# Down weights of the experts asked for on ScalarE's queue instead of SyncE's

## The chip, the cores and the metric

The kernel runs on one core of one Trainium2 chip. The metric is the device time of one execution in microseconds (us), as the median of several runs. The core has five engines that each work through an instruction list of their own: TensorE (PE, matmuls), VectorE (DVE), ScalarE (ACT), GpSimd (POOL) and SyncE (SP, which only waits and asks for transfers). Transfers between HBM and on-chip memory are carried by 16 DMA engines. An engine asks for one with a short instruction and goes on; the data lands later, and a semaphore tells of it.

## What is computed

One layer of a diffusion backbone on 640 tokens (128 of a prompt, 512 latent) of width 1024, in float32: modulation vectors, a projection, a Fourier mixer and a windowed attention, an output projection, and then a mixture of experts, which is where the change lies:

```python
h = modulate(rms_norm(x, p['norm2']), shift, scale)
idx, gates = route(xf, w_router, router_bias)          # 8 of 64 experts for each token
hb = jax.nn.silu(xb @ w_gate[e]) * (xb @ w_up[e])      # for the tokens of expert e
rows = hb @ w_down[e]
routed = segment_sum(rows * gate, token)
shared = (jax.nn.silu(xf @ ws_gate) * (xf @ ws_up)) @ ws_down
x = x + gate * (routed + shared)
```

Each expert has a gate and an up matrix (1024 x 256) and a down matrix (256 x 1024), 1 MB each. All 64 experts are read, 192 MB in all. At the end each token's eight rows are summed, added to the residual, and normalized.

## The kernel before

The first third of the time computes everything ahead of the experts. Then the routed tokens are handled in tiles of 32 rows, four tiles to a block of 128 rows, 49 blocks (0 to 48, `NQ`) in the usual case. The experts are taken in an order fixed at build time by size rank (`ORDER`); "place n" below is the n-th expert of this order, 0 to 63. An expert fills 2 to 5 tiles, so a block holds tiles of one to a few experts. `FIRST[n]` and `LAST[n]` give the first tile of place n and the last block that uses it.

Weights have five homes on the chip (`SLOTS`, `homes`). Place n uses home n % 5, so its gate and up halves (`load_gate_up`, two requests of 1 MB, lines 617 to 620) may only be asked for when the gate/up product of block `LAST[n - 5]` is done (semaphore `s_g`), and its down half (`load_down`, line 623) when the down product of that block is done (`s_y`). Before, all of these are requests of SyncE (lines 648 to 666): in its list the gate/up of place n stands ahead of the down of place n - 1, and each of them waits in turn. The number of the expert at place n comes from the routing; SyncE loads it into a register from the row `eid` ahead of the request (line 649). The first five places have requests of their own (lines 637 to 646, and line 660 for the down half of place 4).

TensorE runs a software pipeline over pairs of blocks (lines 2229 to 2246): down product of block b - 2, gate/up of b, down of b - 1, gate/up of b + 1, then transposes for what follows. Line 2181 is the gate/up product (64 matmuls a block), line 2201 the down product (32 matmuls), line 2153 the transposes of gathered token rows. A gate/up product waits for the weights of each place that begins in its block (`gate_up_in`, line 2178), a down product likewise (`down_in`, line 2197). Places 11 and 12 begin in block 7, place 59 in block 45.

ScalarE, in the same pipeline (lines 1116 to 1134), copies half of each down product out with the gates (`y_out`, line 1099, which waits for `s_y` first), computes the silu (line 1110), copies half of the transposed tokens (line 1088) and all of the transposed h (line 1092). VectorE does the other halves. GpSimd gathers token rows (line 759) and scatters result rows (line 773) with requests on a queue of its own. Behind the loop ScalarE handles blocks 44, 45 and 46 (lines 1129 to 1134; `KEPT` is 47): silu of 46, copy of down product 45, transposed tokens for 48, copy of h of 46, copy of down product 46.

Of the kernel before, what the change touches and what calls it, by code (L numbers as in the profile page):

```python
# [40 lines left out]
E = 64  # L41
# [31 lines left out]
LAST = tuple((FIRST[n] + UNITS[r] - 1) // 4 for n, r in enumerate(ORDER))  # L73
# [3 lines left out]
SLOTS = 5  # L77
RBUF = 12
NROW = NTOK * TOPK
SLOT = 6144  # L80
# [63 lines left out]
def build(nc, x_prompt, x_sample, cache_k, cache_v, c, c_ctx, w_mod, b_mod, norm1, w_in, w_fourier, sink,  # L144
# [3 lines left out]
    with ctx:  # L148
        def sb(name, shape, dt=F32):
            return ctx.enter_context(nc.sbuf_tensor(name, shape, dt))  # L150

        def sem(name):
            return ctx.enter_context(nc.semaphore(name))
# [13 lines left out]
        def view(reg, off, *dims):  # L167
            n = int(np.prod(dims))
            v = reg[:, off:off + n]
            if len(dims) == 2:  # L170
                v = v.rearrange("p (a b) -> p a b", a=dims[0])
            if len(dims) == 3:
                v = v.rearrange("p (a b c) -> p a b c", a=dims[0], b=dims[1])
            return v

        def slot(s):
            return s * SLOT
# [132 lines left out]
        eid = sb("eid", [1, E + XBLK], I32)  # L310
# [98 lines left out]
        s_eid = sem("expert_ids_ready")  # L409
        s_gu = [sem(f"gate_up_slot{i}_then_rows_in") for i in range(SLOTS)]  # L410
        s_dn = [sem(f"down_slot{i}_then_rows_in") for i in range(SLOTS)]
# [27 lines left out]
        s_y = sem("block_down_done")  # L439
# [30 lines left out]
        def arrived(eng, what, n):  # L470
# [5 lines left out]
        homes = (view(ring, slot(3), SLOT), view(ring, slot(0), SLOT), view(ring, slot(1), SLOT), view(reg_p, 0, SLOT),  # L476
                 view(ring, slot(2), SLOT))
# [7 lines left out]
        def at_least(eng, s, value):  # L485

            if not isinstance(value, int) or value > 0:
                eng.wait_ge(s, value)
# [42 lines left out]
        KEPT = NQ - 2  # L531

        def scattered(b):

            return 16 * (b // 2)

        def y_banks(b):

            return (0, 1) if b == KEPT else (5, 6)

        def xt_banks(b):

            return (5, 6) if b >= 2 and b % 2 == 0 and b < KEPT else (0, 1)
# [3 lines left out]
        wd_v = w_down.rearrange("l e (p k) n -> (l e) p (k n)", p=P)  # L547
# [7 lines left out]
        def _(sp):  # L555
# [58 lines left out]
            def rows_of(w, e):  # L614
                return w[e] if isinstance(e, int) else w[bass.ds(e, 1)].rearrange("e p n -> (e p) n")
# [6 lines left out]
            def load_down(n, e):  # L622
                sp.dma_start(homes[n % SLOTS][:, 4096:SLOT], rows_of(wd_v, e)).then_inc(s_dn[n % SLOTS], 16)
# [13 lines left out]
            e = {n: sp.value_load(eid[0:1, n:n + 1], min_val=0, max_val=E - 1) for n in range(FIXED, SLOTS)}  # L637
# [10 lines left out]
            def next_gate_up(n):  # L648
                e[n] = sp.value_load(eid[0:1, n:n + 1], min_val=0, max_val=E - 1)
                sp.wait_ge(s_g, LAST[n - SLOTS] + 1)  # L650
                load_gate_up(n, e[n])

            def next_down(n):
                sp.wait_ge(s_y, LAST[n - SLOTS] + 1)
                load_down(n, e[n])

            for n in range(SLOTS, SLOTS + 3):
                next_gate_up(n)
            sp.wait_ge(s_shd, T)
            load_down(4, e[4])  # L660
            next_down(SLOTS)
            next_down(SLOTS + 1)
            for n in range(SLOTS + 3, E):
                next_gate_up(n)
                next_down(n - 1)
            next_down(E - 1)

            sp.wait_ge(s_trip, 1)
            groups = sp.value_load(trip[0:1, 0:1], min_val=0, max_val=XGROUPS)
# [173 lines left out]
        def _(act):  # L843
# [242 lines left out]
            def xt_half(b, p, source=bank[0]):  # L1086
                act.wait_ge(s_xt, b + 1)
                act.copy(xg_t[:, p, 0:512], source[:, :]).then_inc(s_xa, 1)

            def h_t_out(cb, p):  # L1090
                act.wait_ge(s_ht, cb + 1)
                act.copy(h_t[:, p, :], bank[4][:, 0:2 * P]).then_inc(s_he, 1)  # L1092

            def y_half(cb, p, scattered, gate, source=5):
                act.wait_ge(s_y, cb + 1)

                at_least(act, s_yo[p], scattered)
                act.wait_ge(s_gc, cb + 1)
                act.activation(yb[:, p, 0:512], bank[source][:, :], ACT.Copy, scale=gate).then_inc(s_ya, 1)  # L1099
# [7 lines left out]
            def silu(b, p):  # L1107
                act.wait_ge(s_g, b + 1)
                at_least(act, s_h, b - 1)
                act.activation(sg[:, p, :], bank[2 + p][:, 0:F], ACT.Silu).then_inc(s_sg, 1)  # L1110

            def y_out(b):
                y_half(b, b % 2, scattered(b), gate_s[:, b:b + 1], y_banks(b)[0])

            act.sem_inc(s_eact, 1)
            for b in range(0, KEPT - 1, 2):
                if b == 2:
                    act.wait_ge(s_shx, T)
                if b:
                    y_out(b - 2)  # L1120
                silu(b, 0)
                if b:
                    y_out(b - 1)
                silu(b + 1, 1)
                h_t_out(b, 0)
                for n in range(b + 2, b + 4):
                    xt_half(n, n % 2, bank[xt_banks(n)[0]])
                h_t_out(b + 1, 1)
            y_out(KEPT - 3)
            silu(KEPT - 1, 0)  # L1130
            y_out(KEPT - 2)
            xt_half(KEPT + 1, 0, bank[xt_banks(KEPT + 1)[0]])
            h_t_out(KEPT - 1, 0)
            y_out(KEPT - 1)
# [1193 lines left out]
```

## Time and profile before

| | us |
|---|---|
| median of 3 runs | 1040.44 |
| lowest and highest | 1039.18 and 1041.02 |
| the profiled execution | 1041.05 |
| its span, first to last instruction | 1039.2 |

A row of busy time gives us, share of the span and number of instructions for each engine. PEclk is TensorE's granted clock, 1.00 being 2.4 GHz and 0.50 being 1.2 GHz. "DMA share" is the mean busy share of the 16 DMA engines. A wait is idle time of an engine, put down to what ended it. In the chain of waits, a DMA piece runs from the request to the landing. A "q" behind an engine's name marks its sequencer: the request, not the data. The tile `ring` holds four of the five homes, `reg_p` the fifth.

### The profile page before, as it was taken

The numbers are of one execution on the slowest core, as the hardware profiler recorded it, in microseconds if no ns is written. First come the engines' busy times: TensorE is split into PE (matmuls) and PEld (weight loads), VectorE is DVE, ScalarE is ACT, GpSimd is POOL, SyncE is SP. The second block draws the span as 40 slices with busy tenths as digits, with TensorE's granted clock in tenths as the row PEclk, the third lists the DMA queues.
The fourth block names the chain that finished last, engine by engine and source line by source line (L and its number), as shares of the span: only waits on it lengthen the run. The fifth ranks groups of instructions, "written<-read, shape, count | busy, mean of one in ns | idle before, by whom it ended". The sixth has DMA issues, their size and how long they took to land.

```text
span 1039.2 us, 17719 instructions
## 1 busy us (share of the span) xinstructions
PE 1001.7 (96%) x7077; PEld 447.0 (43%) x7077; DVE 335.5 (32%) x850; ACT 230.0 (22%) x547; POOL 161.5 (16%) x233
## 2 busy tenths in 40 slices
PE   6999999999999999999999999999999999988996
PEld 4435556565455553443333333343333333423242
DVE  1022226765236772331111111121111111212387
ACT  2131105665123230121111111121111111212111
POOL 1000010300231022112221112112211121111000
PEclk8999999999999999999999999999999999999999
DMA  9994409400100199999999999999999999998895
GB/s 323 384 340 182 162 32 241 184 2 1 61 23 38 48 412 388 391 409 424 421 419 421 420 421 415 414 420 416 413 419 411 413 395 395 422 372 327 353 409 237
DMA packets 66852, 321.62 MB, mean 309 GB/s; under 512 B 9752, under 2 KB 18608, under 8 KB 39760
## 3 DMA queue, kind: packets, MB, share of 16 engines
q1 hardware_dynamic: 50352, 272.71, 65.9%
q0 software_dynamic: 14240, 43.34, 10.6%
q10 hardware_dynamic: 2176, 4.41, 1.1%
q8 instruction: 58, 0.95, 0.4%
q14 instruction: 26, 0.21, 0.1%
HBM read 298.76 MB, written 31.39 MB: 318 GB/s over the span
## 4 chain that ended last, share of the span: by engine, by line
PE 88%; DMA 6%; DVE 2%; ACT 2%; issue 1%; SPq 0%; DVEq 0%; ACTq 0%
PE bank L2181 30%; PE bank L2201 15%; PE bank L1943 7%; PE bank L1742 6%; DMA ring<-in_w_up 4%; PE bank L1726 4%; PE bank L2153 4%; PE bank L2037 3%; PE bank L2300 3%; PE bank L1970 2%; PE bank L2050 2%; PE bank L2291 2%; PE bank L2043 2%; PE bank L1956 2%; PE bank L1791 1%
## 5 line engine op out<-in xcount | busy, mean ns | idle before, releaser
L2181 PE MATMUL bank<-ring,reg_h 128*32 128x512 f32 x2448 | 334.0, 596 | 7.4 <-DMA ring<-in_w_up 3.7
L2181 PEld LDWEIGHTS bank<-ring,reg_h 128*32 128x32 f32 x2448 | 98.7, 111 | 192.4 <-issue 192.3
L2201 PE MATMUL bank<-ring,reg_y 128*32 128x512 f32 x1224 | 170.5, 594 | 2.9 <-ACT reg_y L1092 2.0
L2181 PE MATMUL bank<-reg_p,reg_h 128*32 128x512 f32 x688 | 142.2, 597 | 0.0
L1572 DVE TENSOR_TENSOR reg_h<-reg_p,bank 128x256 f32<-128x256 f32 x49 | 20.6, 421 | 322.5 <-ACT reg_p L1110 302.9
L1110 ACT ACTIVATE reg_p<-bank 128x256 f32<-128x256 f32 x49 | 18.8, 384 | 311.0 <-PE bank L2181 311.0
L773 POOL DMA_INDIRECT expert_rows<-reg_y,rowc x47 | 47.2, 1004 | 239.6 <-DVE reg_y L1557 229.2
L2201 PEld LDWEIGHTS bank<-ring,reg_y 128*32 128x32 f32 x1224 | 46.5, 110 | 83.8 <-issue 79.1
L1557 DVE TENSOR_SCALAR reg_y<-bank,reg_p 128x512 f32<-128x512 f32 x49 | 36.8, 751 | 131.0 <-PE bank L2201 131.0
L2201 PE MATMUL bank<-reg_p,reg_y 128*32 128x512 f32 x344 | 72.3, 593 | 0.0
L1943 PE MATMUL bank<-ring,reg_h 128*128 128x512 f32 x160 | 70.3, 594 | 0.0
L1099 ACT ACTIVATE reg_y<-bank,reg_p 128x512 f32<-128x512 f32 x49 | 33.7, 688 | 151.1 <-PE bank L2201 147.4
L1742 PE MATMUL bank<-ring,reg_h 128*128 128x384 f32 (+2 forms) x192 | 63.2, 487 | 0.0
L2181 PEld LDWEIGHTS bank<-reg_p,reg_h 128*32 128x32 f32 x688 | 38.7, 111 | 46.5 <-issue 46.5
L759 POOL DMA_INDIRECT reg_h<-h_rows,tokc x49 | 51.2, 1045 | 39.2 <-POOL tokc L788 18.5
L2153 PE MATMUL bank<-keep,reg_h 128*128 128x128 f32 x392 | 48.5, 276 | 0.0
L2153 PEld LDWEIGHTS bank<-keep,reg_h 128*128 128x128 f32 x392 | 46.0, 192 | 2.7 <-issue 1.7
L1742 PEld LDWEIGHTS bank<-ring,reg_h 128*128 128x128 f32 x192 | 36.0, 190 | 25.7 <-issue 12.6
L1943 PEld LDWEIGHTS bank<-ring,reg_h 128*128 128x128 f32 x160 | 29.8, 190 | 34.6 <-issue 34.6
L1726 PE MATMUL bank<-ring,reg_h 128*128 128x512 f32 x96 | 43.0, 596 | 0.6 <-ACT reg_h L884 0.6
L1546 DVE COPY reg_h<-bank 128x512 f32<-128x512 f32 x49 | 33.9, 692 | 19.3 <-PE bank L2153 19.2
L1334 DVE CUSTOM_DVE_ANT_0 ring<-bank,reg_b,nsink 128x512 f32<-128x512 f32 (+2 forms) x60 | 34.5, 614 | 11.2 <-PE bank L1927 11.1
(294 smaller groups left out, 993.3 us busy)
## 6 DMA issues: line engine op xcount, KB each, us to landing
ring<-in_w_gate SPq DMA_DIRECT2D x51, 1024.0 KB
ring<-in_w_up SPq DMA_DIRECT2D x51, 1024.0 KB
ring<-in_w_down SPq DMA_DIRECT2D x51, 1024.0 KB, 20.7
ring<-in_w_mod SPq DMA_DIRECT2D x20, 1024.0 KB, 6.5
ring<-expert_rows SPq DMA_DIRECT2D x19, 1024.0 KB, 16.3
reg_p<-in_w_gate SPq DMA_DIRECT2D x13, 1024.0 KB
reg_p<-in_w_up SPq DMA_DIRECT2D x13, 1024.0 KB
reg_p<-in_w_down SPq DMA_DIRECT2D x13, 1024.0 KB
```

What stands on the lines that cost most here:

```text
L759: pool.indirect_dma_start(out=xg[:, p, :], out_offset=None, in_=h2_dram, in_offset=bass.IndirectOffsetOnAxis(ap=tokc[:, p:p + 1], axis=0), ...
L773: pool.indirect_dma_start(out=y_dram, out_offset=bass.IndirectOffsetOnAxis(ap=rowc[:, p:p + 1], axis=0), in_=yb[:, p, :], in_offset=None, ...
L1099: act.activation(yb[:, p, 0:512], bank[source][:, :], ACT.Copy, scale=gate).then_inc(s_ya, 1)
L1334: dve.tensor_tensor_reduce(prob[:, p % 3, b, 0:nk], bank[2 * (p % 2) + b][:, 0:nk], masks[:, m0:m0 + len(keys), :].rearrange("p a b -> p ( ...
L1546: dve.tensor_copy(xg_t[:, p, 512:1024], source[:, :]).then_inc(s_xb, 1)
L1557: dve.tensor_scalar(yb[:, p, 512:1024], bank[source][:, :], gate, None, ALU.mult).then_inc(s_yb, 1)
L1726: last = pe.matmul(bank[2 + 3 * t + g][:, :], h1t[:, k, t * P:(t + 1) * P], w[:, 512 * g:512 * g + 512], start=(k == 0), stop=(k == KD - 1))
L1742: last = pe.matmul(bank[4 + g % 2][:, 0:WIDTHS[g]], h1t[:, k, t * P:(t + 1) * P], win_part(k, g), start=(k == 0), stop=(k == KD - 1))
L1943: last = pe.matmul(bank[2 * (t % 2) + hf][:, :], mix_t[:, k, t * P:(t + 1) * P], w, start=(k == 0), stop=(k == KD - 1))
L2153: last = pe.transpose(bank[banks[k // 4]][:, (k % 4) * P:(k % 4 + 1) * P], v[:, k, :], ident)
L2181: last = pe.matmul(bank[2 + p][R * j:R * j + R, :], xg_t[:, p, k * P + R * j:k * P + R * j + R], w_gu(homes[n % SLOTS])[:, k], start=(k == ...
L2201: last = pe.matmul(bank[y_banks(b)[hf]][R * j:R * j + R, :], h_t[:, p, i * P + R * j:i * P + R * j + R], w_dn(homes[n % SLOTS])[:, i, 512 ...
```

## The change

SyncE asks for the gate and up halves of places 5 to 63 alone; its requests for their down halves (`next_down`) go. ScalarE asks for those instead: a new helper `next_downs(b)` stands behind each copy `y_out(b)` and, for every place n whose home is freed by block b, loads the expert's number into a register, waits for `s_y`, and asks for the down half on ScalarE's own queue with the same semaphore as before. A wait for the expert numbers (`s_eid`) stands ahead of the loop. The down halves of places 0 to 4 stay with SyncE. No product, tile or home changes.

```diff
--- before.py
+++ after.py
@@ -650,20 +650,12 @@
                 sp.wait_ge(s_g, LAST[n - SLOTS] + 1)
                 load_gate_up(n, e[n])
 
-            def next_down(n):
-                sp.wait_ge(s_y, LAST[n - SLOTS] + 1)
-                load_down(n, e[n])
-
             for n in range(SLOTS, SLOTS + 3):
                 next_gate_up(n)
             sp.wait_ge(s_shd, T)
             load_down(4, e[4])
-            next_down(SLOTS)
-            next_down(SLOTS + 1)
             for n in range(SLOTS + 3, E):
                 next_gate_up(n)
-                next_down(n - 1)
-            next_down(E - 1)
 
             sp.wait_ge(s_trip, 1)
             groups = sp.value_load(trip[0:1, 0:1], min_val=0, max_val=XGROUPS)
@@ -1112,23 +1104,36 @@
             def y_out(b):
                 y_half(b, b % 2, scattered(b), gate_s[:, b:b + 1], y_banks(b)[0])
 
+            def next_downs(b):
+                for n in range(SLOTS, E):
+                    if LAST[n - SLOTS] == b:
+                        e = act.value_load(eid[0:1, n:n + 1], min_val=0, max_val=E - 1)
+                        act.wait_ge(s_y, b + 1)
+                        act.dma_start(homes[n % SLOTS][:, 4096:SLOT], wd_v[bass.ds(e, 1)].rearrange("e p n -> (e p) n"))\
+                           .then_inc(s_dn[n % SLOTS], 16)
+
+            act.wait_ge(s_eid, 1)
             act.sem_inc(s_eact, 1)
             for b in range(0, KEPT - 1, 2):
                 if b == 2:
                     act.wait_ge(s_shx, T)
                 if b:
                     y_out(b - 2)
+                    next_downs(b - 2)
                 silu(b, 0)
                 if b:
                     y_out(b - 1)
+                    next_downs(b - 1)
                 silu(b + 1, 1)
                 h_t_out(b, 0)
                 for n in range(b + 2, b + 4):
                     xt_half(n, n % 2, bank[xt_banks(n)[0]])
                 h_t_out(b + 1, 1)
             y_out(KEPT - 3)
+            next_downs(KEPT - 3)
             silu(KEPT - 1, 0)
             y_out(KEPT - 2)
+            next_downs(KEPT - 2)
             xt_half(KEPT + 1, 0, bank[xt_banks(KEPT + 1)[0]])
             h_t_out(KEPT - 1, 0)
             y_out(KEPT - 1)
```

## Rows read from the trace of the kernel before

**Rows 1.** Which engine is full: busy time of each engine over the whole span

```profile
PE 1001.7 (96%) x7077; PEld 447.0 (43%) x7077; DVE 335.5 (32%) x850; ACT 230.0 (22%) x547; POOL 161.5 (16%) x233
```

**Rows 2.** Busy time by stretch: us, engines in turn, PEclk, DMA share, GB/s

```profile
425.00:430.00 5.00, 5.00 (x52) 1.76 (x47) 0.75 (x1) 0.69 (x1) 2.22 (x4) 1.00 0.93 343
...
600.00:650.00 50.00, 50.00 (x461) 19.12 (x457) 8.24 (x20) 7.93 (x16) 10.73 (x17) 1.00 1.01 418
926.10:929.50 3.40, 2.74 (x16) 0.88 (x20) 0.00 (x0) 0.00 (x0) 0.03 (x1) 0.50 1.03 386
```

**Rows 3.** Whom TensorE waited for, 360 to 1000 us: total, times, longest

```profile
PE bank L2181 <- DMA ring<-in_w_up: 3.7, 2, 3.3
```

**Rows 4.** The chain that ended last: start us, us, what, around TensorE's two waits

```profile
460.18 21.95 DMA ring<-in_w_up
...
901.83 24.79 DMA ring<-in_w_up
926.76 8.40 PE bank L2181 x64
...
941.21 6.87 PE bank L2181 x64
```

**Rows 5.** Transfers by tile: count, KB each, median us from issue to landing

```profile
ring<-in_w_down SPq DMA_DIRECT2D x51, 1024.0 KB, 20.7
...
reg_h<-h_rows,tokc POOLq DMA_INDIRECT x49, 10.8
...
expert_rows<-reg_y,rowc POOLq DMA_INDIRECT x47, 8.7
```

**Rows 6.** SyncE's requests in order of time: start us, us, line, what

```profile
425.13 1.95 SPq L623 DMA_DIRECT2D ring<-in_w_down  x2
...
458.66 0.33 SPq L623 DMA_DIRECT2D ring<-in_w_down  x1
459.75 0.33 SPq L619 DMA_DIRECT2D ring<-in_w_gate  x1
...
460.69 0.34 SPq L623 DMA_DIRECT2D ring<-in_w_down  x1
...
471.59 0.33 SPq L623 DMA_DIRECT2D ring<-in_w_down  x1
...
481.89 0.33 SPq L623 DMA_DIRECT2D reg_p<-in_w_down  x1
...
897.03 0.33 SPq L619 DMA_DIRECT2D reg_p<-in_w_gate  x1
...
900.32 0.33 SPq L623 DMA_DIRECT2D ring<-in_w_down  x1
901.40 0.33 SPq L619 DMA_DIRECT2D ring<-in_w_gate  x1
...
913.20 0.33 SPq L623 DMA_DIRECT2D reg_p<-in_w_down  x1
...
921.12 0.38 SPq L623 DMA_DIRECT2D ring<-in_w_down  x1
```

**Rows 7.** ScalarE in order of time: start us, us, line, what [idle before]

```profile
425.18 0.69 ACT L1099 ACTIVATE reg_y<-bank,reg_p 128x512 f32<-128x512 f32 x1 [3.70 <-issue]
...
478.46 0.39 ACT L1110 ACTIVATE reg_p<-bank 128x256 f32<-128x256 f32 x1 [6.18 <-PE bank L2181]
481.89 0.69 ACT L1099 ACTIVATE reg_y<-bank,reg_p 128x512 f32<-128x512 f32 x1 [3.05 <-PE bank L2201]
...
951.57 0.69 ACT L1099 ACTIVATE reg_y<-bank,reg_p 128x512 f32<-128x512 f32 x1 [3.05 <-PE bank L2201]
952.64 0.59 ACT L1088 COPY reg_h<-bank 128x512 f32<-128x512 f32 x1 [0.38 <-PE bank L2153]
```

**Rows 8.** Instructions on the list of expert numbers: duration ns min/median/max

```profile
L649 SPq TENSOR_LOAD <-eid x59: 263/270/285, 394.1 to 944.2; - x59
```

**Rows 9.** TensorE at the down product of block 46 [idle before]

```profile
953.55 3.64 PE L2201 MATMUL bank<-ring,reg_y 128*32 128x512 f32 x32 [0.71 <-ACT reg_y L1092]
```

## The prediction

> **What bounds the kernel now.** I read the busy line of the page first. TensorE works 1001.7 of 1039.2 us, 96%; ScalarE has 230.0 us of work and so a great deal of idle time [rows 1]. In the expert loop TensorE has no idle time at all over a 50 us stretch. The same stretch has the 16 DMA engines at a share of 1.01 and 418 GB/s [rows 2]. So two resources are full there, and the question is what either can still give. From 360 to 1000 us TensorE waited for expert weights only twice, 3.7 us in total, 3.3 us the longer time, so the other was 0.4 us, both times for an up half [rows 3]. The chain of waits shows where: one up half asked for at 460.18 took 21.95 us (it lands at 482.13), the other, asked for at 901.83, took 24.79 us (926.62) [rows 4]. After the long wait the 64 matmuls of a gate/up took 8.40 us instead of 6.87, because the granted clock was 0.50 from 926.1 to 929.5, its 1.2 GHz level [rows 2, 4]. So weights cost 0.4 + 3.3 + 1.5 = 5.2 us in all. That is the most that any better order of transfers can win.
>
> Landing times say why the weights are late. A 1 MB down load needs 1.049 MB / 418 GB/s = 2.5 us of all engines, yet its median time to landing is 20.7 us [rows 2, 5]. The remainder is queue: SyncE's requests stand behind one another, about 20 us deep. A scatter of POOL, on another queue, lands in 8.7 us and a gather in 10.8 us, in the same traffic [rows 5]. A request on another queue thus does not wait behind SyncE's backlog; it takes its share of the engines at once. TensorE waited for gate and up loads and never for a down load [rows 3]: in TensorE's order the down product of a block comes after the gate/up of the next one, so down weights have time to spare and gate/up weights have none.
>
> **What the change does, part by part.** *SyncE loses its waits for the down product.* Some gate/up requests are made earlier. Place 12 is asked for at 459.75, right behind a down request at 458.66 that had waited for a down product; place 59 at 901.40, behind one at 900.32, although place 58, whose home the same block's gate/up frees, went out at 897.03 [rows 6]. Place 59 so gains 901.4 - 897.0 = 4.4 us of request time, place 12 something like it. In a queue 20 us deep an earlier place counts only by what it passes, and on SyncE's queue only down loads could be passed, and those leave it. I put this at nothing in itself; its cover is the backlog, and if that were gone it would be worth up to 4.4 us per request.
>
> *Down loads now stand in a queue of their own.* They no longer queue behind gate/up loads but beside them, and every one asked for while a gate/up load stands in SyncE's queue goes ahead of it. I count, for the two loads that TensorE waited for, the downs that stood behind them before.
> - Place 12's up half lands at 482.13. Two downs were asked for after its gate half, at 460.69 and 471.59 [rows 6]; both now pass it: 2 x 2.5 = 5.0 us. That moves its landing past 487, and so a third, asked for at 481.89 before, comes in as well: on ScalarE it is asked for some 1.8 us later, at 483.7, with 3.4 us of place 12 left, and at half share it puts in its own 2.5 us. Together 7.5 us.
> - The first downs, at 425.13, go out while the engines are not full (share 0.93) [rows 2, 6]. On ScalarE they come behind a copy of 0.69 us that begins at 425.18 and a register load, so 1.5 us later [rows 7], and all that follows in the saturated stretch is late by that: 1.5 us.
> - Landing of place 12: 482.13 + 9.0 = 491.1. TensorE is ready at about 481.9, when ScalarE starts to copy that down product [rows 7]. Wait 9.2 us instead of 0.4: +8.8. Such an idle time drops the clock as the 3.3 us one did: +1.5 [rows 2, 4].
> - From there TensorE is 10.3 us later against the loads, and those have this much more time. Place 59: TensorE comes at 923.4 + 10.3 = 933.7. Its load, due at 926.6 + 1.5 = 928.1, is passed by the two downs of 913.20 and 921.12 [rows 6], both freed by one down product and now asked for at 913.2 + 10.3 + 1.7 = 925.2; 2.9 us of it are left and take 5.8 at half share, to 931.0. No wait there: -3.3 - 1.5 = -4.8.
>
> The price of one passing down has bounds: 0 (the engines take requests in the order in which they were made, whatever the queue) and 2.5 us (whole load goes ahead). I take 2.5, since the gathers' and scatters' 8.7 to 10.8 us against 20.7 are near to passing the whole backlog [rows 5]. With two passing downs at place 12 rather than three and none of the 1.5 us, the first wait is 5.0 and TensorE 6.1 us later after it; place 59 is then passed by both its downs, lands at 926.6 + 5.0 = 931.6, and TensorE, there at 923.4 + 6.1 = 929.5, waits 2.1 us, with or without a fall of the clock: waits and clock come to +3.0 to +4.5 instead of +5.5: the end depends little on it, because place 59 is passed whenever TensorE is early.
>
> The trace has gathers and scatters passing. The Trainium skill states it as a rule (DMA: Bandwidth & Descriptors, Queues, rings and completion order): each DMA engine goes round the queues that have work, packet by packet, and ScalarE and SyncE each own one queue on the same 16 engines. By it the passing would be whole, as in the sum above; no row here shows ScalarE's queue in such traffic.
>
> *ScalarE issues 59 loads.* One costs a register load of 0.27 us [rows 8], its checks and the issue; on SyncE the step from one request to the next with all of it takes 459.75 - 458.66 = 1.09 us [rows 6]. Their wait for the down product is one that the copy ahead has already passed. In the loop they stand between that copy and the silu, where ScalarE is idle for about 6.2 us [rows 7], so one or two of them (1.1 or 2.2 us) cost nothing. There is one place without this cover: the last two, behind the copy of block 45 at 951.57. What follows is the transposed half for block 48 at 952.64 after only 0.38 us of idle time, then the copy of h for block 46 [rows 7], and TensorE already waits 0.71 us for that before the down product of block 46 [rows 9]. There 2.2 - 0.4 = 1.8 us go onto the path. If the loop's cover were gone as well, 59 x 1.1 = 65 us would be the bill, but 6.2 us per block leave no room for that.
>
> *Sum*: +8.8 + 1.5 - 4.8 + 1.8 = +7.3 us. The profiled execution took 1041.05 us (span 1039.2 and 1.85 around it), 0.6 us over the median 1040.44. So 1041.05 + 7.3 = 1048.4 for it, and 1040.44 + 7.3 = 1047.7 us in terms of the median.
>
> **Rivals.** (1) *Faster: the order of requests decides.* If ScalarE's downs do not pass loads asked for earlier, then the earlier requests do count: place 59 goes ahead of the down of 900.32 and gains 2.5 of its 3.3 us, the clock need not fall (1.5), place 12's 0.4 goes; with 1.8 for the tail, -2.6: 1037.8 us. For it: these requests really are held back by down waits [rows 6]. Against: POOL's transfers visibly pass. It decides from the point where a down takes less than about a quarter of the engines while gate/up loads are queued.
>
> (2) *Much slower: three queues.* Gathers and scatters get a third rather than a half while downs run, and the waits come at several places. TensorE waits for no gather now, so this needs them to land much later than their 10.8 us [rows 5]. With one more 3 to 5 us wait and its clock drop on top of the sum: 1053 to 1055 us.
>
> (3) *Same: order makes no difference.* The two effects cancel (one passing down lost, one gained), and the tail's 1.8 is lost in the noise: 1040 to 1042.5 us. The engines are full either way and bytes do not change, which speaks for it; that TensorE waits for one kind of load alone speaks against it. The Trainium skill, same page, Issuing engines are not separate DMA queues, says that asking from several engines only saves the time to issue. By that rule alone 1040.4 would stay, since SyncE's issue time of 0.33 us is on no path here; I give it the chance of this rival.
>
> **How the numbers follow.** Forecast (downs pass, place 12 waits long): 0.68, with 1043 to 1051 by the bounds. Rival 1: 0.14. Rival 2: 0.08. Rival 3: 0.10. A measurement of this kernel tells about 0.2%, 2.1 us. Slower by more: 0.68 + 0.08 = 0.76; within: 0.10; faster by more: 0.14. The range leaves out most of rival 1 and the upper end of rival 2: 1039.5 to 1054.
>
> **What would show it.** In the profile after: the downs' time to landing falls from 20.7 us to under 12; TensorE's wait for an up half in the block of place 12 (about 482 us) is 5 us or more, with a low clock behind it; the one near 926 is gone or shorter; TensorE's idle time before the down product of block 46 grows from 0.71 to about 2.5 us; ScalarE's silu still starts right behind TensorE's gate/up. The forecast is wrong if downs on ScalarE's queue still take about 20 us, if the wait at 482 is under 1 us, or if the DMA engines move clearly more than 418 GB/s.

## The result, and the profile after

Before 1041.02 us, after 1047.43 us, medians of nine runs each; the ratio is 1.0052, 95% interval 1.0034 to 1.0069, which is 5.4 us (3.5 to 7.2) slower; the two medians themselves are 6.4 us apart, inside the interval. The forecast was +7.3 us and 1047.7 us. The profiled execution of the changed kernel took 1044.97 us, 2.5 us less than the median, so its gains and losses are to be read against the 1041.05 us of the profiled execution before: +3.9 us.

The page after: span, busy time of each engine, and the two queues of SyncE (q1) and ScalarE (q10) with packets, MB and share of the 16 engines.

```profile
span 1043.2 us, 17957 instructions
...
PE 1000.7 (96%) x7077; PEld 446.8 (43%) x7077; DVE 335.6 (32%) x850; ACT 230.0 (22%) x547; POOL 161.6 (15%) x233
...
q1 hardware_dynamic: 41856, 210.84, 51.3%
q10 hardware_dynamic: 10672, 66.28, 15.7%
```

The same work is done in a longer span: no engine has more to do. 66.28 MB now go over ScalarE's queue, where 4.41 MB went before.

Whom TensorE waited for from 360 to 1000 us: total, times, longest. They answer to [rows 3].

```profile
PE bank L2186 <- DMA ring<-in_w_up: 7.1, 1, 7.1
...
PE bank L2206 <- ACT reg_y L1084: 3.0, 3, 1.8
```

Two waits of 0.4 and 3.3 us for an up half have become one of 7.1 us. TensorE also waits longer for ScalarE's copy of h, up to 1.8 us, where the kernel before has:

```profile
PE bank L2201 <- ACT reg_y L1092: 2.0, 3, 0.8
```

The chain that ended last (start us, us, what), to be held against [rows 4]:

```profile
456.94 33.02 DMA ring<-in_w_up
...
490.10 8.52 PE bank L2186 x64
...
932.58 6.87 PE bank L2186 x64
...
958.90 3.64 PE bank L2206 x32
```

The up half of place 12, asked for at 456.94, takes 33.02 us instead of 21.95 and lands at 489.96; the 64 matmuls behind it take 8.52 us instead of the 6.87 of a full clock. In block 45, at 932.58, there is no wait, and 6.87 us show a full clock. The down product of block 46 starts 5.35 us later than the 953.55 of [rows 9].

Three stretches after (us, engines in turn, PEclk, DMA share, GB/s); the second is that of [rows 2]:

```profile
450.00:500.00 50.00, 42.88 (x380) 16.64 (x373) 5.98 (x15) 6.01 (x14) 7.14 (x12) 0.93 1.02 422
600.00:650.00 50.00, 50.00 (x464) 19.25 (x456) 8.22 (x20) 7.92 (x16) 10.11 (x18) 1.00 1.01 408
900.00:950.00 50.00, 50.00 (x460) 18.28 (x456) 8.24 (x20) 7.93 (x16) 9.70 (x16) 1.00 1.00 394
```

And the first and the last of them before:

```profile
450.00:500.00 50.00, 49.57 (x459) 19.61 (x452) 8.24 (x20) 7.93 (x16) 10.94 (x18) 1.00 1.01 416
900.00:950.00 50.00, 46.68 (x416) 17.61 (x412) 8.23 (x20) 7.92 (x16) 8.48 (x14) 0.97 0.90 347
```

In the first two stretches the DMA engines are as full as before (422 against 416 GB/s, 408 against 418); the second queue has brought no bandwidth. TensorE loses 6.7 us in the first stretch, with a mean clock of 0.93, and gains 3.3 us in the last.

ScalarE after (start us, us, line, what, idle before) around the requests that the forecast counted:

```profile
426.32 0.69 ACT L1091 ACTIVATE reg_y<-bank,reg_p 128x512 f32<-128x512 f32 x1 [3.71 <-issue]
427.25 1.75 ACTq L1112 DMA_DIRECT2D ring<-in_w_down  x2
...
460.49 1.41 ACTq L1112 DMA_DIRECT2D ring<-in_w_down  x2
...
473.43 0.34 ACTq L1112 DMA_DIRECT2D ring<-in_w_down  x1
...
483.72 0.34 ACTq L1112 DMA_DIRECT2D reg_p<-in_w_down  x1
```

Four downs, of places 10 to 13, are asked for between 460.49 and 483.72 while the gate/up of place 12 stands in SyncE's queue. The one of place 10 stood ahead of it before; the other three stood behind it. The first two rows show the first downs 2.1 us later than at 425.13 [rows 6], of which 1.1 us is ScalarE's copy itself, which begins at 426.32 instead of 425.18: this execution was that much behind already ahead of the first moved request.

By these rows: 1.1 us ahead of the moved requests, 7.1 - 0.4 = 6.7 for the wait in block 7, 8.52 - 6.87 = 1.65 for the clock, -3.3 and -1.5 for the wait and the clock in block 45, and 1.05 at block 46 (below) make 5.7 us, against 5.35 for the start of that down product. From there to the end the execution after took 1.4 us less than the one before, which nothing here explains.

### The profile page after: what moved, and what is told of

Read it like the earlier page. It is cut to its first block, busy times and chain, and to the rows that moved or that the text cites. A ratio compares the mean times of both kernels' runs of the same rounds, so it can differ in the third digit from the quotient of the medians.

```text
span 1043.2 us, 17957 instructions
## 1 busy us (share of the span) xinstructions
PE 1000.7 (96%) x7077; PEld 446.8 (43%) x7077; DVE 335.6 (32%) x850; ACT 230.0 (22%) x547; POOL 161.6 (15%) x233
## 3 DMA queue, kind: packets, MB, share of 16 engines
q10 hardware_dynamic: 10672, 66.28, 15.7%
## 4 chain that ended last, share of the span: by engine, by line
PE 89%; DMA 5%; DVE 2%; ACT 2%; issue 1%; SPq 0%; ACTq 0%; DVEq 0%; POOLq 0%
PE bank L2186 30%; PE bank L2206 15%; PE bank L1948 7%; PE bank L1747 6%; PE bank L1731 4%; PE bank L2158 4%; PE bank L2042 3%; DMA ring<-in_w_up 3%; PE bank L2305 3%; PE bank L1975 2%; PE bank L2055 2%; PE bank L2296 2%; PE bank L2048 2%; PE bank L1961 2%; PE bank L1796 1%
## 5 line engine op out<-in xcount | busy, mean ns | idle before, releaser
L2186 PE MATMUL bank<-ring,reg_h 128*32 128x512 f32 x2448 | 332.7, 595 | 10.7 <-DMA ring<-in_w_up 7.1
L1948 PE MATMUL bank<-ring,reg_h 128*128 128x512 f32 x160 | 70.3, 594 | 0.0
L1731 PE MATMUL bank<-ring,reg_h 128*128 128x512 f32 x96 | 45.2, 620 | 0.7 <-ACT reg_h L876 0.7
```

The costliest lines, as they stand in the source:

```text
L1731: last = pe.matmul(bank[2 + 3 * t + g][:, :], h1t[:, k, t * P:(t + 1) * P], w[:, 512 * g:512 * g + 512], start=(k == 0), stop=(k == KD - 1))
L1948: last = pe.matmul(bank[2 * (t % 2) + hf][:, :], mix_t[:, k, t * P:(t + 1) * P], w, start=(k == 0), stop=(k == KD - 1))
L2186: last = pe.matmul(bank[2 + p][R * j:R * j + R, :], xg_t[:, p, k * P + R * j:k * P + R * j + R], w_gu(homes[n % SLOTS])[:, k], start=(k == ...
```

## The experiments

Theory ("passing" in the expectations): each down load on ScalarE's queue goes ahead of gate/up loads that stand in SyncE's, and one of these, place 12, had no time to lose. Rivals: ScalarE's additional instructions delay the loop; the first downs come too late; the order of requests makes no difference in a full queue. Every kernel with some downs on ScalarE has the change with a test: the rest stay with SyncE, in their old position.

```diff
+def by_act(n):
+    return n == 12
...
+            def next_down(n):
+                if not by_act(n):
+                    sp.wait_ge(s_y, LAST[n - SLOTS] + 1)
+                    load_down(n, e[n])
...
-                    if LAST[n - SLOTS] == b:
+                    if LAST[n - SLOTS] == b and by_act(n):
```

### One, two and three downs

The first three of these kernels ran once each, so their waits are read and not their times.

**Place 12's down alone on ScalarE.**

> The kernel before, but the down of place 12 alone is asked for by ScalarE. Theory (passing): one load of 1 MB goes ahead of the gate/up of place 12, so the wait in block 7 is 0.4 + 2.5 = 2.9 us. Rival (one load of 1 MB in the other queue is spread over the time that is left and costs little): under 1 us.

TensorE's waits for weights (total, times, longest):

```profile
PE bank L2199 <- DMA ring<-in_w_up: 4.0, 1, 4.0
```

The wait in block 7 is 4.0 us. In two kernels below that change no request ahead of this load it is 1.3 us rather than 0.4, so one load costs 4.0 - 1.3 = 2.7 to 4.0 - 0.4 = 3.6 us here: more than the 2.5 us of the theory's price, far more than the rival's. The wait in block 45 is gone with it. By the rule of the Trainium skill (DMA: Bandwidth & Descriptors, Queues, rings and completion order) the engines go round the queues that have work. A load that is asked for later and still delays an earlier one agrees with that.

**Places 12 and 13**, with `n in (12, 13)`.

> The downs of places 12 and 13 on ScalarE, the others on SyncE as before. Theory (passing): the down of place 13 is asked for at about 483.7 us, when the gate/up of place 12, due at 484.6 by now, has only 0.9 us left; at half share it ends 0.9 us later: wait in block 7 of 3 to 4.5 us.

```profile
PE bank L2199 <- DMA ring<-in_w_up: 4.3, 1, 4.3
```

The second load adds 0.3 us, less than that wait varies by: it is asked for at 482.63, when place 12, which lands at 485.78, is nearly in.

**Places 11, 12 and 13**, with `n in (11, 12, 13)`, in one execution.

> The downs of places 11, 12 and 13 on ScalarE, the others on SyncE as before. Theory (passing): all three go ahead of the gate/up of place 12, the last one as far as there is time: wait in block 7 of 6 to 8 us, as much as in the changed kernel with all 59 on ScalarE (7.1), and none in block 45. Rival (the first downs on ScalarE, or all of them, make the early wait): 3 us or less.

```profile
PE bank L2199 <- DMA ring<-in_w_up: 11.7, 1, 11.7
```

And in several executions, with a second profile.

> The kernel with the downs of places 11, 12 and 13 alone on ScalarE, now timed, and with a second profile. Theory (the three loads that go ahead of place 12 make the whole loss of the changed kernel): 4 to 8 us slower than before, ratio 1.004 to 1.008, wait in block 7 of 7 to 12 us, none in block 45. Rival (the 11.7 us of its first profile were one execution's accident, and the loss needs all 59 loads): under 2 us slower.

```profile
PE bank L2199 <- DMA ring<-in_w_up: 10.7, 1, 10.7
```

11.7 and 10.7 us, (10.7 - 1.3) / 3 = 3.1 to (11.7 - 0.4) / 3 = 3.8 us for each load. The 11.7 us lie well over the 6 to 8 that were expected of the first profile. The median is 1048.28 us against 1042.19, ratio 1.0053 (1.0032 to 1.0075): three of the 59 requests cost as much as the whole change, 1.0052. The rival that ScalarE's work in the loop or all 59 loads are needed falls here.

**Places 5 to 13**, with `n <= 13`.

> ScalarE asks for the downs of places 5 to 13 alone, SyncE for those of 14 to 63 as before the change. Theory (passing): place 12 is passed by the same three downs, so the wait in block 7 is 6 to 8 us with a low clock behind it, and since TensorE is then late against everything there is no wait in block 45; the tail's 1.1 us on ScalarE is gone: 4 to 5 us slower than before, about 1046 us. Rival (the cost is spread over the loop, by ScalarE's 59 requests or by three queues): at most 1 us slower, since 50 of the 59 are back.

```profile
PE bank L2199 <- DMA ring<-in_w_up: 8.1, 1, 8.1
```

Ratio 1.0041 (1.0022 to 1.0061), 1045.66 us, with 50 of 59 downs back on SyncE: most of the loss is made in the first blocks. But the wait is 3 us shorter than with 11, 12 and 13 alone. What the two differ in is where the downs of places 5 to 10 are asked for. With these gone from SyncE's list the gate/up requests ahead of block 7 are made earlier, and the down of place 10 stands in the other queue. Which of the two gives the 3 us was not separated.

### Without the three

> As the changed kernel, but the downs of places 11, 12 and 13, the three that pass place 12, are asked for by SyncE in their old order. Theory (passing): the wait in block 7 falls from 7.1 to under 2 us; other loads are passed as in the changed kernel and without the long early wait TensorE has no time in hand, so a wait of 2 to 5 us comes up later in the loop; in all 1 to 4 us less than the changed kernel. Rival (the first downs, asked for later on ScalarE, make place 12 late): the wait in block 7 stays at 5 to 7 us.

This kernel has `n not in (11, 12, 13)`.

```profile
PE bank L2199 <- DMA ring<-in_w_up: 2.5, 1, 2.5
...
PE bank L2199 <- DMA reg_p<-in_w_up: 0.4, 1, 0.4
```

From 7.1 us to 2.5, and 0.4 us for a later load. Ratio 1.0014 (1.0005 to 1.0023), 1042.09 us: without these three, most of the 0.52% is gone, though 56 downs are on ScalarE. The expected "under 2 us" is missed: of the 6.7 us by which the early wait grew, 2.1 are not theirs. The wait of 2 to 5 us that was expected later in the loop came as 0.4 us. And in the changed kernel the three loads cost 7.1 - 2.5 = 4.6 us, 1.5 each (one profile of each kernel), less than half of what they cost with all else as before. So there is no fixed price for a load that passes; why the three cost less when the downs of places 5 to 10 are on ScalarE too is open.

**Places 14 to 63**, with `n >= 14`.

> The reverse: ScalarE asks for the downs of places 14 to 63, SyncE for those of 5 to 13 as before the change. Theory (passing): block 7 waits 0.4 us as before; later gate/up loads that land only just in time are now passed by one or two downs, so a new wait of 2 to 5 us comes up somewhere between 530 and 660 us, or the one in block 45 grows to 5 us and more; with the clock's 1.5 us and the tail's 1.1 us 3 to 6 us slower than before. Rival (only the first requests of the loop matter): no new wait, 1 us slower than before by the tail.

```profile
PE bank L2199 <- DMA ring<-in_w_up: 2.4, 2, 1.3
PE bank L2199 <- DMA reg_p<-in_w_up: 2.2, 1, 2.2
```

The 1.3 us are block 7's. Two waits are new, 1.1 us near 520 us and 2.2 us near 546 us. But the loss of 3 to 6 us did not come: ratio 1.0003 (0.9989 to 1.0018). The new waits replace the 3.3 us of block 45 and its low clock, which the expectation had left in. Time that TensorE loses early is time that later loads gain: block 45 waits neither here nor in the changed kernel. By this reading what counts is the largest delay of any load against TensorE, not the sum over loads.

### ScalarE's own cost

**The last two downs back on SyncE**, with `n < 62`.

> As the changed kernel, but the downs of places 62 and 63, the two that ScalarE asks for behind the copy of block 45, are asked for by SyncE. Theory for the tail: TensorE's idle time before the down product of block 46 goes back from 1.76 to 0.71 us, and the end with it: 1 us less than the changed kernel; the wait in block 7 stays at about 7 us. Rival (that idle time comes from the scatter or from the landing of a weight): it stays at 1.76 us.

In the changed kernel ScalarE (first fence) and TensorE at the down product of block 46 (second) look like this:

```profile
955.87 0.69 ACT L1091 ACTIVATE reg_y<-bank,reg_p 128x512 f32<-128x512 f32 x1 [3.05 <-PE bank L2206]
956.55 0.34 ACTq L1112 DMA_DIRECT2D ring<-in_w_down  x1
957.61 0.34 ACTq L1112 DMA_DIRECT2D reg_p<-in_w_down  x1
957.99 0.59 ACT L1080 COPY reg_h<-bank 128x512 f32<-128x512 f32 x1 [1.44 <-issue]
```

```profile
958.90 3.64 PE L2206 MATMUL bank<-ring,reg_y 128*32 128x512 f32 x32 [1.76 <-ACT reg_y L1084]
```

And in the experiment, TensorE at that product, and its wait for weights:

```profile
956.73 3.64 PE L2219 MATMUL bank<-ring,reg_y 128*32 128x512 f32 x32 [0.71 <-ACT reg_y L1097]
```

```profile
PE bank L2199 <- DMA ring<-in_w_up: 7.3, 1, 7.3
```

The idle time goes from 1.76 us back to 0.71, the wait in block 7 stays. So 1.05 us at this place are ScalarE's two requests. The ratio, 1.0030 (1.0017 to 1.0043), is less than the change's 1.0052, but the intervals overlap; the microsecond is shown by the rows, not by the times.

**Only the register loads on ScalarE**, all requests on SyncE as before:

```diff
+            def next_numbers(b):
+                for n in range(SLOTS, E):
+                    if LAST[n - SLOTS] == b:
+                        act.value_load(eid[0:1, n:n + 1], min_val=0, max_val=E - 1)
+                        act.wait_ge(s_y, b + 1)
...
                 if b:
                     y_out(b - 2)
+                    next_numbers(b - 2)
```

> The kernel before, with SyncE asking for everything as it did; ScalarE in addition loads the 59 expert numbers into a register at the places where the changed kernel asks for downs, and asks for nothing. It is ScalarE's share of the cost by itself, but for the issue. Theory (passing): no wait in block 7 beyond 0.4 us, block 45 as before, at most 1 us at block 46: 0 to 1 us slower than before. Rival (ScalarE's additional work delays the loop): 3 us and more slower.

```profile
PE bank L2192 <- DMA ring<-in_w_up: 4.7, 2, 3.4
...
PE bank L2212 <- ACT reg_y L1092: 2.0, 3, 0.8
```

Two waits, 1.3 us in block 7 and 3.4 in block 45, and no more than 0.8 us for ScalarE's copy of h: as before the change, but for 0.9 us in block 7. Ratio 1.0009 (0.9998 to 1.0020). The instructions have their cover. This kernel leaves out the requests themselves; in the changed kernel, with requests, ScalarE's silus wait for TensorE's gate/up product as often as in the kernel before, 45 times from 430 to 960 us:

```profile
ACT reg_p L1102 <- PE bank L2186: 286.7, 45, 15.0
```

### Other orders on SyncE's one queue

If a load that passes delays the one it passes by about 3 us, a gate/up load that itself passes a down should win about as much. Nothing of the change is needed for that.

**Two requests moved**: gate/up of place 12 ahead of the down of 10, of place 59 ahead of that of 57.

```diff
             for n in range(SLOTS + 3, E):
-                next_gate_up(n)
+                if n not in (12, 59):
+                    next_gate_up(n)
+                if n + 1 in (12, 59):
+                    next_gate_up(n + 1)
                 next_down(n - 1)
```

> The kernel before with two requests moved on SyncE: the gate/up of place 12 goes ahead of the down of place 10, that of place 59 ahead of the down of place 57; nothing on ScalarE. Theory (passing, 2.5 us for each load): the wait in block 7 is gone, the one in block 45 falls from 3.3 to about 1 us, the clock does not fall behind it; the two downs have over 15 us in hand and land 5 us later: 3 to 4 us faster than before, ratio 0.996 to 0.997. Rival (what a load wins by passing another is lost in a full queue by the next one): same as before, the waits at other places.

```profile
PE bank L2184 <- DMA ring<-in_w_up: 0.4, 1, 0.4
```

Two stretches (columns as above):

```profile
450.00:500.00 50.00, 50.00 (x460) 20.18 (x456) 8.24 (x20) 7.93 (x16) 10.49 (x18) 1.00 1.02 421
...
900.00:950.00 50.00, 49.29 (x450) 19.22 (x446) 9.44 (x24) 9.04 (x19) 9.68 (x16) 1.00 0.97 385
```

One wait of 0.4 us remains, near 644 us, and none in blocks 7 and 45; the clock stays at 1.00, where the last stretch had 0.97 before. The profiled execution is the shortest of the six, 1034.14 us. The median is 1037.61 us against 1041.87, ratio 0.9963 (0.9948 to 0.9977): 3.9 us faster than before, and faster than the changed kernel. The order in which loads stand works in both directions. The two requests also go out earlier, since they no longer wait for a down product; what that gives by itself was not separated.

**All requests in the order in which the homes come free.**

```diff
+            asks = [(2.5, 4, first_down)]
+            for n in range(SLOTS, E):
+                asks += [(2 * LAST[n - SLOTS], n, next_gate_up), (2 * LAST[n - SLOTS] + 3, n, next_down)]
+            for when, n, ask in sorted(asks, key=lambda a: a[:2]):
+                ask(n)
```

> All requests stay on SyncE's one queue, but are made in the order in which TensorE frees the homes, so no gate/up request stands behind the wait of a later-freed down. Theory (passing: a gate/up load is late by 2.5 us for each down load that goes ahead of it): the load of place 12 now goes ahead of the down of place 10 and that of place 59 ahead of the down of place 57, 2.5 us each; the wait of 0.4 us in block 7 is gone, the one of 3.3 us in block 45 is 0.8 us or less, no low clock behind it: 4 to 5 us less than before, 1036 to 1037 us. Rival (order inside a full queue makes no difference): 1041 us and both waits as before.

```profile
PE bank L2200 <- DMA ring<-in_w_down: 8.8, 1, 8.8
PE bank L2180 <- DMA ring<-in_w_up: 1.7, 1, 1.7
...
PE bank L2200 <- DMA reg_p<-in_w_down: 1.1, 1, 1.1
```

This was to be 4 to 5 us faster and is slower: ratio 1.0019 (1.0008 to 1.0031). The gate/up waits shrink to 1.7 us, but now TensorE waits 8.8 us for a down load, the one of place 60 in block 46, and 1.1 us for another. I had given downs time to spare without limit; one of them, asked for behind the last gate/up loads, has none.

**The same, with the downs of places 8 and 60 at their old place.**

```diff
+            sooner = {8: 2 * LAST[10 - SLOTS] - 0.1, 60: 2 * LAST[62 - SLOTS] - 0.1}
...
-                asks += [(2 * LAST[n - SLOTS], n, next_gate_up), (2 * LAST[n - SLOTS] + 3, n, next_down)]
+                asks += [(2 * LAST[n - SLOTS], n, next_gate_up),
+                         (sooner.get(n, 2 * LAST[n - SLOTS] + 3), n, next_down)]
```

> All requests on SyncE in the order in which the homes come free, but the downs of places 8 and 60, whose loads ended the two waits for a down there, keep their old place ahead of the gate/up of 10 and of 62. Theory (passing): those waits (1.1 and 8.8 us) go, the gate/up waits stay under 2 us in all: 3 to 5 us faster than before, ratio 0.995 to 0.997. Rival: with gate/up loads asked for sooner there is always some down that comes too late; waits for downs of 3 us and more at other blocks, no faster than before.

```profile
PE bank L2182 <- DMA ring<-in_w_up: 3.9, 2, 2.4
...
PE bank L2182 <- DMA reg_p<-in_w_up: 0.3, 1, 0.3
```

No wait for a down is left, but 4.2 us for up halves, where under 2 were expected, are. They are not in blocks 7 and 45 but near 542, 647 and 941 us, the last of them the longest. Ratio 0.9986 (0.9975 to 0.9997): 1.5 us faster than before, half of the least that was expected, and behind the version with two requests moved. Moving all requests frees the two tight loads and makes others late.

## Why the prediction was right, and where it was not

*What bounds the kernel* held: TensorE and the DMA engines stay full after the change (1.01 and 408 GB/s in the stretch of [rows 2]), and TensorE's only long wait for weights is for an up half. That downs have time to spare held for the orders of the kernels before and after; asked for in the order of freed homes, one of them kept TensorE waiting 8.8 us.

*The passing of the downs* held as a mechanism, with its place: one wait in block 7, low clock behind it, none in block 45. Its size did not. "The price of one passing down ... I take 2.5" is mis-sized: a load cost 2.7 to 3.8 us in the kernel otherwise as before, and 1.5 us in the changed kernel, where the three that were put at 7.5 us cost 4.6. The 2.5 us give a load all 16 engines; that gathers and scatters take their share meanwhile would lengthen it, which is argued and not shown. "I put this at nothing in itself", on SyncE's earlier requests, is not borne out either. With the same three downs in front, block 7 waits 10.7 to 11.7 us when SyncE's list is nearly as before, and 8.1 or 7.1 us when its early downs, or all, are gone from it; without the three it waits 0.4 to 1.3 us with the old list and 2.5 us with the new. The list without the early downs thus helps in the one case and hurts in the other, and what it is worth by itself stays open. Forecast 9.2 us of wait, measured 7.1 in the profile. The side sum for two passing downs was 0.4 us short: its own terms give +3.4 to +4.9, not +3.0 to +4.5.

*The first downs, 1.5 us late*: 427.25 against 425.13, less the 1.1 us that this execution was late anyway, is about 1.0 us. That place 12 is late by as much is not shown; without the three downs its wait is still 1.2 to 2.1 us longer than before, which would fit.

*The low clock*, +1.5 and -1.5: 8.52 us after the wait, 6.87 in block 45, as forecast.

*ScalarE's 59 loads*: no cost seen in the loop, as forecast. The tail's 1.8 us was mis-sized, 1.05 us: the first of the two requests starts at 956.55, when the copy that began at 955.87 ends, so its register load had run during the copy (the two register loads start at 955.9 and 956.9); only the second takes its full 1.06 us.

*The sum* came nearer than its terms, by luck: +7.3 us were forecast, and the medians are 6.4 us apart, 5.4 by the ratio. The terms by the rows are 6.7 + 1.65 - 4.8 + 1.05 = 4.6 us, in an execution that took 2.5 us less than the median.

*Rivals.* "Much slower" did not come: no gather or scatter stands among what TensorE waited for. "Faster" needed that downs don't pass, which place 12's down alone refutes. "Same" is the rule that asking from several engines only saves the time to issue (Trainium skill, DMA: Bandwidth & Descriptors, Issuing engines are not separate DMA queues): the trace agrees as to bandwidth, but the order in which loads come in did change, and that was worth 0.52%. One of the signs that I had named cannot be read: the profile after has no landing times for ScalarE's downs.

## What to carry to other kernels

With the DMA engines full, the second queue brought no bandwidth here (422 against 416 GB/s); it decided who was served first. So keep out of it what has time to spare, and look for the one load without any: three of 59 requests by themselves cost as much as the whole change, and without them about a quarter of the loss was left. That the load the busy engine waits for gains from a queue of its own was not tried here; moving two requests in the one queue won 0.37%. Count the largest delay of any load rather than their sum, since a wait gives every later load as much time.

## What was not expected

A 1 MB load that passes another delayed it by 2.7 to 3.8 us in traffic of 420 GB/s, where its bytes alone are 2.5 us, but three of them by only 1.5 us each when the earlier downs were on ScalarE's queue too. And the register load that ScalarE needs for a request behind a copy cost no time of its own there: it ran during the copy, as the rows around 956.55 show.
